# Softmax of the attention layer: dividing the pair's output by summed turned probabilities instead of scaling the probabilities

## What was changed

The exponentials no longer write their sums, and the probabilities stay unscaled; GpSimd's function is removed. Behind the value products of a pair, TensorE multiplies a 128x64 matrix of ones with the same turned probabilities into the other half of the pair's bank, so that each of a head's 64 rows holds that head's sums. VectorE takes the reciprocal of these 128x256 sums from PSUM and multiplies the output by it on the way to SBUF, where it copied before. The waits of VectorE and TensorE go to one semaphore per head, set behind the exponentials.

```diff
         def turn_probs_pe(h):
-            pe.wait_ge(probs_scaled.sem, probs_scaled.due(pe, TT))
+            pe.wait_ge(pair_probs_ready.sem, pair_probs_ready.due(pe))
...
         def pair_values_pe(p):
...
-                    last = pe.matmul(bank[pair_rows[e], to], VT[:, s, h * 64:h * 64 + 64], PT[h % 4][:, frm], start=s == 0, stop=s == 1, skip_group_check=True)
+                    pe.matmul(bank[pair_rows[e], to], VT[:, s, h * 64:h * 64 + 64], PT[h % 4][:, frm], start=s == 0, stop=s == 1, skip_group_check=True)
+            for s, (to, frm) in enumerate(((slice(T, 2 * T), slice(0, T)), (slice(T + P, 2 * T), slice(T, CAUSAL)))):
+                for e in range(2):
+                    h = 2 * p + e
+                    last = pe.matmul(bank[pair_rows[e], to], ones[:, 0:64], PT[h % 4][:, frm], start=s == 0, stop=s == 1, skip_group_check=True)
             last.then_inc(done, 1)
...
-            def invert_sums(h):
-                dve.wait_ge(probs_ready.sem, probs_ready.due(dve))
-                dve.reciprocal(SM[h % 4], SM[h % 4])\
-                   .then_inc(sums_inverted.sem, 1)
-                dve.wait_ge(sums_inverted.sem, sums_inverted.due(dve))
...
             def take(p):
                 bank, full, free = vbanks.empty()
                 dve.wait_ge(full.sem, full.due(dve))
-                dve.tensor_copy(O[:, p, :], bank[:, 0:T])\
+                dve.reciprocal(PAIR_SUMS, bank[:, T:2 * T])\
+                   .then_inc(vector_step.sem, 1)
+                dve.wait_ge(vector_step.sem, vector_step.due(dve))
+                dve.tensor_tensor(O[:, p, :], bank[:, 0:T], PAIR_SUMS, ALU.mult)\
                    .then_inc(free.sem, 1)
...
                 if 1 <= p <= DK:
-                    invert_sums(2 * p - 1)
+                    dve.wait_ge(pair_probs_ready.sem, pair_probs_ready.due(dve))
                 if p < DK:
                     scores(2 * p + 1)
-                    invert_sums(2 * p)
+                    dve.wait_ge(pair_probs_ready.sem, pair_probs_ready.due(dve))
...
-        def attend_pairs_g():
-            for h in range(16):
-                gp.wait_ge(sums_inverted.sem, sums_inverted.due(gp))
-                for t in range(TT):
-                    scaled_rows = PR[h % 4][:, ROWS[t]]
-                    gp.tensor_scalar(scaled_rows, scaled_rows, SM[h % 4][:, t:t + 1], None, ALU.mult)\
-                      .then_inc(probs_scaled.sem, 1)
...
-                    act.activation(PR[h % 4][:, ROWS[t]], SC[h % 2][:, ROWS[t]], ACT.Exp, bias=MX[h % 2][:, t:t + 1],
-                        scale=-1.0, accum_out=SM[h % 4][:, t:t + 1])\
-                       .then_inc(sig.sem, 1)
-                    act.wait_ge(sig.sem, sig.due(act))
+                    last = act.activation(PR[h % 4][:, ROWS[t]], SC[h % 2][:, ROWS[t]], ACT.Exp, bias=MX[h % 2][:, t:t + 1],
+                        scale=-1.0)
+                last.then_inc(pair_probs_ready.sem, 1)
```

More of the change, by code:

```diff
@@ L323, in program @@
         SC, PR, PT = ([buf(CAUSAL) for _ in range(n)] for n in (2, 4, 4))
-        MX, SM = [buf(TT) for _ in range(2)], [buf(TT) for _ in range(4)]
+        MX, PAIR_SUMS = [buf(TT) for _ in range(2)], buf(T)
         place[0] = AR - 2 * 3 * D - (PACKS - FIRST_PACKS) * P
@@ L499, in program @@
         positions_landed = sem("positions_landed")
-        probs_ready = sem("probs_ready")
+        probs_ready, pair_probs_ready = sem("probs_ready"), sem("pair_probs_ready")
         probs_scaled = sem("probs_scaled")
@@ L1225, in exponentials @@
                 for t in range(TT):
-                    sig = probs_ready if t else scalar_step
-                    act.activation(PR[h % 4][:, ROWS[t]], SC[h % 2][:, ROWS[t]], ACT.Exp, bias=MX[h % 2][:, t:t + 1],
-                        scale=-1.0, accum_out=SM[h % 4][:, t:t + 1])\
-                       .then_inc(sig.sem, 1)
-                    act.wait_ge(sig.sem, sig.due(act))
+                    last = act.activation(PR[h % 4][:, ROWS[t]], SC[h % 2][:, ROWS[t]], ACT.Exp, bias=MX[h % 2][:, t:t + 1],
+                        scale=-1.0)
+                last.then_inc(pair_probs_ready.sem, 1)
             def keep_turned_probs(h):
@@ L3557, in _ @@
                         gp.dma_start(ADA_W[:, s, :], w[k][:, s * n:s * n + n]).then_inc(ada_landed[s].sem, 16)
-                    if (l, k) == (1, 0):
-                        attend_pairs_g()
             for l in range(2):
```

## The computation

```
q, k = rope(rmsnorm(q)) / 8, rope(rmsnorm(k))
for window, dilation in ((128, 1), (512, 4), (2048, 16)):
    m = max(s); p = exp(s - m); den = sum(p); o_i = (p @ v) / den
o = sum(den_i * exp(m_i - m_all) * o_i) / sum(den_i * exp(m_i - m_all))
x = x + o @ w_out
```

## The kernel as it stood

| what | before |
| --- | --- |
| time, median of 3 runs | 2032.61 us (2027.1 to 2034.61) |
| profiled execution, its own time and its span | 2032.39 us, 2030.6 us |
| TensorE, VectorE, ScalarE, GpSimd busy over the span | 96%, 65%, 35%, 4% |
| mean granted TensorE clock | 0.989 of full speed |
| attention, 512 to 544 us: TensorE, VectorE, ScalarE, GpSimd busy | 22.96, 25.42, 25.44, 23.54 us |
| scores on VectorE, one head: mask (L1179), two reductions (L1184) | 558, 286, 420 ns |
| values of one pair on TensorE (L1152), eight matrix passes | 0.87 us |
| scaling of one head on GpSimd (L1218), two instructions | 606 and 924 ns |

### One profiled run, no edit

One profiled execution on the slowest core, in us unless ns is written; L12 is line 12 of the kernel. 1 busy time (PEld: TensorE's weight loads), 2 busy tenths in 40 slices (PEclk: granted clock), 3 DMA queues, 4 the chain that ended last, 5 costly groups with the idle time before them and its releaser, 6 DMA issues.

```text
span 2030.6 us, 41699 instructions
## 1 busy us (share of the span) xinstructions
PE 1940.0 (96%) x18103; PEld 1792.2 (88%) x18103; DVE 1325.0 (65%) x1722; ACT 714.7 (35%) x1023; POOL 77.0 (4%) x123
## 2 busy tenths in 40 slices
PE   7999999999899999999998999988999999999998
PEld 7988999998599999989877889987998887889987
DVE  8896687647648866864775348575764676429654
ACT  5573433434533332240433122243222234113243
POOL 2000000000400000020000000000001000000000
PEclk9999999999999999999999999999999999999999
DMA  8545478943447794636430246454663540235543
GB/s 222 139 135 156 150 245 262 271 128 115 115 142 254 242 265 104 166 105 167 119 100 14 66 112 176 117 146 110 164 164 100 149 130 9 54 96 166 137 123 105
DMA packets 473064, 291.43 MB, mean 144 GB/s; under 512 B 26679, under 2 KB 467484, under 8 KB 472776
## 3 DMA queue, kind: packets, MB, share of 16 engines
q1 hardware_dynamic: 466688, 262.20, 46.3%
q0 software_dynamic: 5312, 25.32, 3.3%
q10 hardware_dynamic: 904, 1.58, 0.3%
HBM read 288.02 MB, written 1.05 MB: 142 GB/s over the span
## 4 chain that ended last, share of the span: by engine, by line
PE 81%; DVE 13%; ACT 3%; issue 2%; DMA 1%; POOL 0%; DVEq 0%; ACTq 0%; SPq 0%
PE bank L705 39%; PE bank L1406 6%; PE bank L1408 6%; PE bank L1407 6%; PE bank L694 4%; PE bank L664 3%; DVE rounded L730 3%; PE bank L885 2%; PE bank L877 2%; PE bank L1609 1%; PE bank L1596 1%; PE bank L787 1%; PE bank L1052 1%; PE bank L1577 1%; PE bank L1458 1%
## 5 line engine op out<-in xcount | busy, mean ns | idle before, releaser
L705 PE MATMUL bank<-rounded 128*128 128x256 f32 (+1 forms) x4584 | 563.7, 283 | 12.8 <-DVE rounded L730 10.2
L705 PEld LDWEIGHTS bank<-rounded 128*128 128x128 f32 (+1 forms) x4584 | 549.6, 189 | 21.8 <-DVE rounded L730 15.2
L730 DVE TENSOR_TENSOR rounded<-arena,rounded 128x1024 fp32r<-128x1024 f32 (+1 forms) x251 | 302.9, 1213 | 98.4 <-ACT rounded L719 84.5
L1406 PE MATMUL bank<-parts 128*128 128x256 f32 x1024 | 290.4, 284 | 1.7 <-DVE parts L2208 1.7
L1407 PE MATMUL bank<-parts 128*128 128x256 f32 x1024 | 289.8, 283 | 0.0
L1408 PE MATMUL bank<-parts 128*128 128x256 f32 x1024 | 289.8, 283 | 0.0
L705 PE MATMUL bank<-common,arena 128*128 128x256 f32 x1280 | 285.4, 380 | 0.0
L705 PEld LDWEIGHTS bank<-common,arena 128*128 128x128 f32 x1280 | 240.1, 189 | 39.8 <-issue 4.8
L770 ACT ACTIVATE arena<-bank 128x512 f32<-128x512 f32 x114 | 67.8, 598 | 436.1 <-PE bank L705 423.4
L1406 PEld LDWEIGHTS bank<-parts 128*128 128x128 f32 x1024 | 196.6, 192 | 2.3 <-issue 1.3
L1407 PEld LDWEIGHTS bank<-parts 128*128 128x128 f32 x1024 | 196.6, 192 | 0.1
(11 more groups left out here) (391 smaller groups left out, 2499.8 us busy)
## 6 DMA issues: line engine op xcount, KB each, us to landing
arena<-in_w_in SPq DMA_DIRECT2D x190, 512.0 KB, 3.8
whole<-in_ffn_w_gate_up SPq DMA_DIRECT2D x44, 1024.0 KB, 5.3
arena<-in_ada_w POOLq DMA_DIRECT2D x32, 768.0 KB, 6.4
whole<-in_ffn_w_down SPq DMA_DIRECT2D x16, 1408.0 KB, 7.1
arena<-in_rec_w_in SPq DMA_DIRECT2D x36, 512.0 KB, 3.8
arena<-in_att_w_qkv SPq DMA_DIRECT2D x24, 512.0 KB, 3.8
arena<-in_rec_w_out SPq DMA_DIRECT2D x16, 512.0 KB, 4.0
arena<-in_mla_w_o SPq DMA_DIRECT2D x16, 512.0 KB, 4.1
```

The costliest lines, as they stand in the source:

```text
L705: last = pe.matmul(psum[s][0:c, m % 2 * T:m % 2 * T + T], w[a][:, k, cols], x[b][:, k, :], start=(k, a, b) == (0, 0, 0), stop=k == job.kt ...
L730: dve.tensor_tensor(raw_view(job_of[u], u, UNIT_LOW), raw, high_view(job_of[u], u).bitcast(F32), ALU.subtract)\
L1406: pe.matmul(bank, w_hi, x_hi, start=start and k == 0, stop=False)
```

## Timing with the edit

The kernel needs nearly the same time, 0.45% more.

| what | before | after |
| --- | --- | --- |
| time, median of 9 runs each | 2031.72 us (2027.10 to 2037.84) | 2043.85 us (2037.51 to 2047.99) |
| ratio to before | | 1.0045, 95% interval 1.003 to 1.0059 |
| profiled execution, its own time and its span | 2032.39 us, 2030.6 us | 2045.16 us, 2043.3 us |
| 512 to 562 us: TensorE, VectorE, ScalarE, GpSimd busy | 40.33, 33.14, 32.00, 24.08 us | 36.50, 38.82, 23.95, 0.00 us |

A forecast was written before the change was run, and what follows sets the result against it. The prediction took VectorE to set the stage's pace: 6.6 us of lateness, less about 2.3 for GpSimd, plus 1.6 and 1.4 on TensorE, made 7.3 us, so 2039.9 us. It named 2039.5 us, range 2034.5 to 2044.0.

The forecast's parts named there:

- the rival that each column of the reciprocal costs a third more: VectorE's wide reciprocal: columns a third dearer than the narrow rows show, giving 2043 us; no separate chance was named.
- The reciprocal's price: VectorE, each pair's 128x256 sums: 6.2 ns per further column from the narrow rows, an estimated 1.74 us.
- The loop: VectorE's turn per pair: 3.70 us becomes 5.07, with TensorE's added ones products (estimated 0.8 us a pair) fitting in.
- the lateness: VectorE before the last scores: five outputs cost 8.9 us, less 2.2 for about 11 unhidden reciprocals, 6.6 us late.
- The end of the stage: TensorE: last two pairs' ones products add 1.6 us, the last output projection piece's wait for reciprocal and product 1.4.
- the credit for GpSimd: Behind the last scores: GpSimd's turn drops out, saving about 2.3 us.
- The sum of 7.3 us: Whole stage: 6.6 us late, about 2.3 saved, 1.6 and 1.4 added; all of it reaches the kernel's end.

## Looking back

### Why the prediction was right in its main step and short by one term

The prediction added its terms up to 2039.9 us, 0.36% slower, and named 2039.5 us in a range of 2034.5 to 2044.0, with 0.77 on a change within 0.5%. Measured were 2043.85 us, and by the ratio a change of 0.45% with an interval of 0.3 to 0.59%. The direction is right. That the median lies inside the range, 0.15 us below its end, is in part luck, as single runs of the changed kernel go from 2037.5 to 2048.0 us; and the interval reaches past 0.5%. The number alone would even speak for the rival that each column of the reciprocal costs a third more, which was to give 2043 us; the trace rules that out, as the next paragraphs show.

**Main cause.** The division of a pair's output needs a reciprocal of 128x256 sums, and it takes 1758 ns on VectorE, the engine that sets the pace of this stage. With a copy of the same 128x256 sums in its place, and everything else of the change kept, the stretch from the first scores of the stage to the second unit of the output projection fell from 49.84 to 41.85 us against 41.65 before the change, and the time was 1.0003 times that of the kernel before (0.999 to 1.0015).

**The reciprocal's price: right.** Rows of 8 and 32 columns, 205 and 354 ns, gave an estimated 1.74 us for 256 columns; 1.758 us was measured, and not the estimated 2.3 us of a column a third dearer. It is the number of columns that matters here. Before the change the 256 tokens of a head lay over 128 rows in two columns, and a reciprocal of 128x2 took 166 ns, so sixteen of them cost 2.7 us. After it the tokens lie along 256 columns, and the eight wide reciprocals cost 14.1 us. Each sum also stands in all 64 rows of its head and is inverted in each of them; no run shows whether fewer rows would cost less.

**The reciprocal's rate.** A product of 128x512 from PSUM takes 691 ns and one of 128x256 takes 424, that is 1.04 ns a column, and the reciprocal's 6.3 ns are six times that. The Trainium skill, "VectorE: DVE Perf Modes", section "First, the fixed hardware budget", says that the reciprocal is an iterative divide with a repeat count of 8. A column that costs several times a product's agrees with that; how the engine divides, no run shows. If the repeat count of that page were the factor, eight times 1.04 ns would be an estimated 8.3 ns a column, above the 6.3 measured, and the measurement decides.

**The loop: right.** Forecast were 5.07 us a pair of heads on VectorE in place of 3.70, with TensorE's products with the matrix of ones, which make the sums, fitting beside VectorE. Measured were 5.09, and without the ones products the loop was still 5.10 us. In the stretch as a whole these products cost 1.80 us, all of it at places where VectorE was not ahead: before the first output, and twice at the end of the stage.

**What the lateness came to: nearly right.** The mask of the last head's scores on VectorE was forecast 6.6 us late and came 6.34 us late, counted from the first scores. That includes 0.51 us of ones products at the first output, which the sum did not have.

**The end of the stage: right in its sum.** TensorE was to lose 0.8 us to the last pair's ones products and 1.4 us to the wait for the last divided output. From the first six pieces of the output projection to its second unit the time grew from 9.20 to 11.42 us, by 2.22 us; without the ones products it was 10.78, so these are 0.64 us of it and the rest 1.58.

**The step that failed: the credit for GpSimd.** The prediction gave back 2.3 us, a figure for which it names no row, because GpSimd's scaling no longer stands between the last scores and the turned probabilities, and took 0.8 us of ones products off that: 1.5 us should have been won between the last head's mask and the first six projection pieces. Only 0.37 us was (4.46 us before, 4.09 after). Without the ones products the 4.46 fell to 3.44 us, so GpSimd's absence was worth 1.02 us in place of 2.3. A wait that the sum had not looked at took more than half of the rest: in ScalarE's program order the copy of turned head 13 stands behind the exponentials of head 15, which wait for the last scores, and TensorE waited 1.24 us for that copy. Before the change TensorE waited for GpSimd (L1218) ahead of turning head 14, and the values of the seventh pair (L1152) followed with no wait for ScalarE:

```profile
543.11 0.55 PE L885 MATMUL bank<-common,arena 128*128 128x128 f32 x3 [1.02 <-POOL arena L1218]
...
543.59 0.87 PE L1152 MATMUL bank<-arena 128*64 128x256 f32 x8
```

With that copy moved ahead of those exponentials the six pieces started 0.75 us earlier. The sum of 7.3 us fell 0.9 us short of the 8.2 us in the trace: 1.1 us too much credit here, less about 0.3 us of lateness forecast too high. Of the 1.1 us the exchanged order explains 0.75; the rest no run takes apart.

**What stays open.** The timed difference is 9.1 us, the stretch's growth 8.2 us; the interval of 6.1 to 12.0 us holds both, but the medians are 12.1 us apart and the two profiled spans 12.7. No run separates an effect of the change outside the stretch from the swing of the clock between runs, 0.983 to 0.989 over the nine runs of the changed kernel.

### What to carry to other kernels

Before moving a division behind a product, count the columns that are inverted and on which engine. Here 2 columns per head became 256 per pair, and the work moved from GpSimd, whose 24.08 us in the stage were on the chain of waits only at its end, to the engine that sets the pace. Rows of the same operation at two small sizes give its price by column, and here the price at 256 columns followed from them (1.74 us estimated, 1.758 measured).

When a slow engine drops out of a chain, look at what stands next in program order on the other engines before booking the whole time as won: the next wait in line may already be there.

### What the runs showed of the hardware

VectorE's reciprocal of fp32 costs 6.3 ns a column against about 1.04 ns of a product, over widths of 8 to 256 columns (203 ns for 8 and 355 ns for 32, both from SBUF, 1758 ns for 256 from PSUM).

Taking GpSimd's 24.08 us out of the stage did not make VectorE's instructions there any faster:

```profile
L1183 DVE SCALAR_TENSOR_TENSOR arena<-bank,common 128x384 f32<-128x384 f32 x16 | 8.9, 558 | 2.7 <-PE bank L1137 1.6
...
L1188 DVE TENSOR_REDUCE arena<-arena 128x1 f32<-128x256 f32 x16 | 6.7, 420 | 0.6
L1188 DVE TENSOR_REDUCE arena<-arena 128x1 f32<-128x128 f32 x16 | 4.6, 286 | 0.6
```

These groups after the change have the same 558, 420 and 286 ns as they had before it, when GpSimd was busy beside them. The Trainium skill, "SBUF — State Buffer", section "Who interferes with whom", states that a VectorE instruction with at most one SBUF input, outside the two-port modes, does not contend with GpSimd; the trace agrees for these three.
